# Where the eight r-gate weight tiles stand among the steps of the gated linear attention

## The chip, the cores and the metric

The kernel runs on one core of one Trainium2 chip. A core has a matmul engine (TensorE, called PE in the profile), VectorE (DVE), ScalarE (ACT), GpSimd (POOL) and SyncE (SP); each runs its own queue of instructions in order, and they wait for one another through semaphores. The metric is the device time of one execution in microseconds. The kernel before takes 2431.86 us (median of three runs, 2430.99 to 2433.17).

## The reference, cut to what matters

One layer of a hybrid decoder is computed for 592 tokens: 16 learned ones and 512 of a prompt, and 8 running sequences with 8 new tokens each. The part in question is the gated linear attention (GLA) and the gate `r` that multiplies its output:

```
xa, ga, q, k, v, r, gl, za, zb = split_in(hn @ w_in)
xc, conv_new = causal_conv(xa, conv_buf, conv_w, conv_b)
ha, h_new = rglru(xc, h0, ...)
o, S_new = gla_scan(qh, kh, vh, gh, S0, front)
o = rmsnorm(o, gla_norm_g).astype(x.dtype).reshape(B, T, GLA_HEADS * GLA_DV)
yb = o * jax.nn.silu(r)
m = jax.nn.sigmoid(za) * (ya @ w_pa) + jax.nn.sigmoid(zb) * (yb @ w_pb)
```

`r` is `hn` times a 1024 x 1024 piece of `w_in`. It depends on nothing of the attention, and is not needed until `yb`. After this layer part an expert retrieval (PEER) follows, which takes most of the kernel's time and has nothing to do with the change.

## The kernel before

A weight matrix is worked through in tiles of 128 output columns. `tile(n)` on PE calls `product` (L471 in the trace), 48 matmuls of 288 columns for one tile, in three parts: high weight times high activation, high times low, low times high. In the trace the 48 stand as 24 pairs. GpSimd makes the high and the low part of tile n (L418 and L421) once PE has finished tile n-2; two pairs of buffers serve all tiles, and SyncE loads the raw weights into four buffers ahead of that, with a copy of a piece of the expert table behind each load (L373, L378).

The order on each engine is written out by hand. The r gate has eight tiles, n = `N_R` to `N_R + 7`; I call them r0 to r7. They are not one stage: they are dealt out as fill between the steps of the attention, which have little matmul work and wait for VectorE. Three numbers at L297 say where each goes:

- `R_FIRST`: how many stand ahead of the chunk loop (L562 on PE, L874 on ACT). There PE has nothing else: VectorE and ScalarE are finishing the scaled queries and keys `qk` (DVE L1291, L1293), for which the first transposes of the chunk loop (PE L572) wait.
- `R_AT`: in which chunks of the prompt one stands (L575). The loop has five chunks. Each transposes its keys (L572), multiplies attention by values (L583) and, but for the first, state by queries (L586), and makes the update of the state (L592), which VectorE adds (DVE L1302).
- `R_BY`: ahead of which of the 8 running sequences one stands (L599). For each, numbered s = 0 to 7 here, PE multiplies its state by its queries (L605, 16 matmuls of 8 columns), waits for a masked copy of the keys (DVE L1354), and makes the state's update (L613, 8 matmuls of 256 columns), which VectorE adds (DVE L1360). ScalarE stores the new state (L911) and loads that of s + 4 into the same place (L869).

ScalarE takes each r tile out of PSUM with the function Silu (`to_dram`, L853) and stores it to memory (L855), at the same place in its own order.

Behind the last sequence VectorE finishes the attention's output and the first convolution (L1338, L1342), for which PE waits ahead of the first small gate matmuls (L627). From there eight rounds follow, one for each 128 channels of the recurrent branch: PE makes two tiles in each, while a chain of ScalarE and VectorE instructions (L930 to L945, L1377 to L1400) runs.

Of the kernel before, what the change touches and what calls it, by code (L numbers as in the profile page):

```python
# [105 lines left out]
def build(nc, xT, trunk, up, down, cols, masks, ident, reset, segmask, iota, wgl, wg, gates, keys, conv0, h0,  # L106
# [187 lines left out]
        return ps[:, 6 + m % 2, :].rearrange("p (t s e) -> p t s e", s=2, e=NK)  # L294


    R_FIRST, R_AT, R_BY = 2, (0, 1, 2, 3), (0, 3)  # L297
    assert R_FIRST + len(R_AT) + len(R_BY) == KT

    def xc(k):  # L300
# [1506 lines left out]
```

## Time and profile before

| what | value |
|---|---|
| median of three runs | 2431.86 us (2430.99 to 2433.17) |
| the profiled execution's own time | 2431.12 us |
| its span | 2429.3 us |
| mean granted TensorE clock | 0.971 of full speed |
| PE busy | 2309.2 us (95%) |
| DVE busy | 1552.3 us (64%) |
| POOL busy | 1177.8 us (48%) |
| ACT busy | 798.0 us (33%) |

How to read it: the busy shares are means over stages that have different limits. The stage of this change lies between 292 and 433 us of the span. The granted clock is 1.00 at 2.4 GHz and 0.50 at 1.2 GHz, and in this kernel's trace it has only these two levels; a value between them in a row is a stretch in which it changed. A matmul's row shows it too: a pair of L471 takes 0.43 us at the higher level and 0.68 us at the lower, and follows the one before after 0.27 or 0.48 us.

### The profile page before, as it was taken

Reading aid. Unit: us, or ns where it says so; the run is one execution under the profiler, and the core shown is the slowest. Engines: PE = TensorE matmul, PEld = TensorE weight load, DVE = VectorE, ACT = ScalarE, POOL = GpSimd, SP = SyncE. Lnnn points to the kernel's source line nnn. Section 1 sums busy time; section 2 is a strip of 40 time slices with the busy share of each in tenths; the row PEclk is TensorE's granted clock in tenths of the full one; section 3 lists DMA queues with packets and bytes.
Section 4 is the critical chain, followed back from the end, with each engine's and each line's share of the span. In section 5 each row is a group of like instructions: output and inputs, shape, how many; then the busy total and the mean of one; then the engine's idle time right before and its main releaser. Section 6 shows DMA issues by size and latency. Waiting matters only on the chain.

```text
span 2429.3 us, 42340 instructions
## 1 busy us (share of the span) xinstructions
PE 2309.2 (95%) x15340; PEld 2231.4 (92%) x15340; DVE 1552.3 (64%) x2889; ACT 798.0 (33%) x1433; POOL 1177.8 (48%) x710
## 2 busy tenths in 40 slices
PE   6999989887998999999999899999999999999997
PEld 6899989786997999999999899999999999999996
DVE  7423713774868149999600777777757777787777
ACT  3212410564112001111111666666633333333332
POOL 4444331333464346666655344444464565565652
PEclk9999996888999999999999899999999999999998
DMA  7344445335565346653333444444579999999973
GB/s 232 122 139 153 129 145 174 106 119 195 175 181 156 104 148 202 212 180 130 126 130 126 149 178 178 178 178 178 186 269 312 324 322 309 339 305 338 312 255 133
DMA packets 318702, 475.27 MB, mean 196 GB/s; under 512 B 18448, under 2 KB 229008, under 8 KB 314784
## 3 DMA queue, kind: packets, MB, share of 16 engines
q1 hardware_dynamic: 185536, 256.47, 33.0%
q10 hardware_dynamic: 110560, 150.56, 18.3%
q0 software_dynamic: 22528, 67.19, 7.8%
q8 instruction: 49, 0.80, 0.1%
q14 instruction: 29, 0.24, 0.0%
HBM read 392.75 MB, written 148.52 MB: 223 GB/s over the span
## 4 chain that ended last, share of the span: by engine, by line
PE 83%; DVE 8%; ACT 4%; issue 2%; ACTq 1%; DMA 1%; POOL 1%; SPq 0%; DVEq 0%; POOLq 0%
PE ps L471 50%; PE ps L730 25%; PE ps L703 2%; PE ps L613 1%; PE ps L662 1%; PE ps L558 1%; PE ps L605 1%; DVE rstd L1392 1%; DVE rr L1382 1%; ACT oh L1018 0%; ACT L853 0%; ACT L933 0%; DVE rstd L1381 0%; DMA w_raw<-in_trunk 0%; PE ps L645 0%
## 5 line engine op out<-in xcount | busy, mean ns | idle before, releaser
L418 POOL TENSOR_SCALAR w_hi<-w_raw 128x1024 fp32r<-128x1024 f32 x225 | 262.7, 1168 | 934.8 <-issue 695.2
L421 POOL TENSOR_TENSOR w_lo<-w_raw,w_hi 128x1024 fp32r<-128x1024 f32 x225 | 577.4, 2566 | 18.8
L471 PE MATMUL ps<-n_hi,w_hi 128*128 128x288 f32 x2048 | 438.1, 295 | 4.5 <-POOL w_lo L421 3.8
L471 PE MATMUL ps<-n_lo,w_hi 128*128 128x288 f32 x2048 | 438.5, 295 | 0.0
L471 PE MATMUL ps<-n_hi,w_lo 128*128 128x288 f32 x2048 | 437.8, 295 | 0.0
L730 PE MATMUL ps<-c_hi,w_lo 128*128 128x448 f32 x1024 | 371.7, 363 | 0.0
L730 PE MATMUL ps<-c_lo,w_hi 128*128 128x448 f32 x1024 | 371.1, 362 | 0.0
L730 PE MATMUL ps<-c_hi,w_hi 128*128 128x448 f32 x1024 | 368.9, 360 | 0.9 <-issue 0.8
L471 PEld LDWEIGHTS ps<-n_hi,w_hi 128*128 128x128 f32 x2048 | 325.7, 188 | 6.0 <-POOL w_lo L421 4.9
L471 PEld LDWEIGHTS ps<-n_hi,w_lo 128*128 128x128 f32 x2048 | 329.8, 188 | 0.0
L471 PEld LDWEIGHTS ps<-n_lo,w_hi 128*128 128x128 f32 x2048 | 328.9, 188 | 0.0
L434 POOL DMA_INDIRECT v_buf<-value_rows,v_idx x128 | 165.9, 1296 | 213.4 <-DVE v_sum L1673 181.5
L471 PE MATMUL ps<-h_hi,w_hi 128*128 128x288 f32 (+1 forms) x1024 | 228.9, 305 | 20.7 <-ACT ga L943 18.0
L1645 DVE TENSOR_TENSOR w_lo<-w_raw,w_hi 128x1024 fp32r<-128x1024 f32 x127 | 155.6, 1225 | 143.1 <-ACT w_hi L1069 143.1
L1069 ACT ACTIVATE w_hi<-w_raw 128x1024 fp32r<-128x1024 f32 x127 | 134.6, 1059 | 290.6 <-PE ps L730 287.6
L471 PE MATMUL ps<-h_lo,w_hi 128*128 128x288 f32 (+1 forms) x1024 | 224.5, 301 | 0.0
L471 PE MATMUL ps<-h_hi,w_lo 128*128 128x288 f32 (+1 forms) x1024 | 223.3, 300 | 0.0
L730 PEld LDWEIGHTS ps<-c_lo,w_hi 128*128 128x128 f32 x1024 | 192.2, 188 | 15.0
L730 PEld LDWEIGHTS ps<-c_hi,w_hi 128*128 128x128 f32 x1024 | 191.5, 187 | 14.9 <-issue 1.0
L730 PEld LDWEIGHTS ps<-c_hi,w_lo 128*128 128x128 f32 x1024 | 192.2, 188 | 10.0
L471 PEld LDWEIGHTS ps<-h_hi,w_hi 128*128 128x128 f32 x1024 | 169.2, 194 | 26.7 <-ACT ga L943 19.9
L440 POOL DMA_INDIRECT s_act<-act_scratch,a_idx x128 | 171.7, 1342 | 41.0 <-issue 38.7
(274 smaller groups left out, 3633.9 us busy)
## 6 DMA issues: line engine op xcount, KB each, us to landing
value_rows<-in_down SPq DMA_DIRECT2D x128, 512.0 KB, 5.2
w_raw<-in_up SPq DMA_DIRECT2D x128, 512.0 KB, 3.3
w_raw<-in_down SPq DMA_DIRECT2D x128, 512.0 KB, 6.5
w_raw<-in_trunk SPq DMA_DIRECT2D x96, 512.0 KB, 3.4
act_scratch<-ast ACTq DMA_DIRECT2D x128, 288.0 KB, 2.1
c_act<-act_scratch ACTq DMA_DIRECT2D x16, 1792.0 KB, 16.8
gate_scratch<-gst ACTq DMA_DIRECT2D x28, 1024.0 KB, 4.3
c_gate<-gate_scratch ACTq DMA_DIRECT2D x15, 1792.0 KB, 25.6
```

The source lines that it names most:

```text
L418: nc.gpsimd.tensor_scalar(w_hi[j % 2][:, :, :], w_raw[j][:, :, :], 1.0, 1.0, ALU.mult, ALU.mult).then_inc(w_hi_done, 1)
L421: nc.gpsimd.tensor_tensor(w_lo[j % 2][:, :, :], w_raw[j][:, :, :], f(w_hi[j % 2][:, :, :]), ALU.subtract).then_inc(w_split, 1)
L434: nc.gpsimd.indirect_dma_start(v_buf[m % VB][:, :], None, v_table, bass.IndirectOffsetOnAxis(ap=v_idx[:, m:m + 1], axis=0)).then_inc(v_in[ ...
L440: nc.gpsimd.indirect_dma_start(s_act[:, m:m + 1], None, a_table, bass.IndirectOffsetOnAxis(ap=a_idx[:, m:m + 1], axis=0)).then_inc(s_act_i ...
L471: last = nc.tensor.matmul(ps[:, 2 * p + a, 0:w], wt[:, k, :], act[:, k, t0 + a * w:t0 + (a + 1) * w], start=k == 0 and part == 0, stop=k = ...
L558: last = nc.tensor.matmul(ps[0:w, 4 + turn % 4, h * P:h * P + w], z[:, zk, c * P:c * P + w], z[:, h, c * P:c * P + w], start=True, stop=True)
L605: last = nc.tensor.matmul(ps[:, 4, g * 64 + s * DEC:g * 64 + (s + 1) * DEC], st_s[s % SB][:, h, d * P:(d + 1) * P], qk[:, h, t0:t0 + DEC], ...
L613: last = nc.tensor.matmul(ps[:, 7 - hp, (h % 2) * DV:(h % 2 + 1) * DV], k_seg[0:LAST, h * DK:(h + 1) * DK], v_nat[0:LAST, CT - 1, h * DV:( ...
L703: last = nc.tensor.matmul(ps[:, 6 + p % 2, t * 2 * P:(t + 1) * 2 * P], oh2[q][:, 2 * (p % 2) + t, :], oh1[q][:, 2 * (p % 2) + t, :, :].rea ...
L730: last = nc.tensor.matmul(ps[:, d, 0:TD], wt[:, k, :], rows[:, k, :], start=begin and k == 0 and part == 0, stop=end and k == KT - 1 and p ...
L1069: A(w_hi[j % 2][:, :, :], w_raw[j][:, :, :], ACT.Copy).then_inc(d_hi_done, 1)
L1645: V.tensor_tensor(w_lo[j % 2][:, :, :], w_raw[j][:, :, :], f(w_hi[j % 2][:, :, :]), ALU.subtract).then_inc(d_lo_done, 1)
```

## The change

The numbers move one r tile. Before, two stand ahead of the chunk loop, one in each of the chunks 0 to 3, and one each ahead of the sequences 0 and 3. Now one stands ahead of the loop, one in each of the chunks 0 to 3, and one each ahead of the sequences 0, 3 and 6. The tiles keep their order, so that every r tile from r1 on comes one place later, and r7 stands ahead of sequence 6. No instruction is added or removed on any engine.

```diff
@@ -294,7 +294,7 @@
         return ps[:, 6 + m % 2, :].rearrange("p (t s e) -> p t s e", s=2, e=NK)
 
 
-    R_FIRST, R_AT, R_BY = 2, (0, 1, 2, 3), (0, 3)
+    R_FIRST, R_AT, R_BY = 1, (0, 1, 2, 3), (0, 3, 6)
     assert R_FIRST + len(R_AT) + len(R_BY) == KT
 
     def xc(k):
```

PE ahead of the chunk loop and in its chunk 0, before the change. The first row ends tile r1, the L471 rows behind the transposes L572 begin tile r2 (of each tile three rows stand for 24), and L583 and L592 are chunk 0's own products.

```order
L471 MATMUL ps<-h_hi,w_lo_56 128x288 x2
L572 MATMUL ps<-idt,qk 128x128 x4
L471 MATMUL ps<-h_hi,w_hi_53 128x288 x2
L471 MATMUL ps<-h_lo,w_hi_53 128x288 x2
L471 MATMUL ps<-h_hi,w_lo_55 128x288 x2
...
L583 MATMUL ps<-attn,v_nat 128x128 x8
L592 MATMUL ps<-v_nat,k_nat 128x256 x4
```

The same place now. The first row ends tile r0, and the tile behind the transposes is r1.

```order
L471 MATMUL ps<-h_hi,w_lo_55 128x288 x2
L572 MATMUL ps<-idt,qk 128x128 x4
L471 MATMUL ps<-h_hi,w_hi_54 128x288 x2
L471 MATMUL ps<-h_lo,w_hi_54 128x288 x2
L471 MATMUL ps<-h_hi,w_lo_56 128x288 x2
...
L583 MATMUL ps<-attn,v_nat 128x128 x8
L592 MATMUL ps<-v_nat,k_nat 128x256 x4
```

What moved: one tile of 24 such rows less stands ahead of the transposes L572.

PE at the last sequences, before the change: state products L605 and updates L613 of the sequences 4 to 7 (the states lie in four buffers, `st_s_86` to `st_s_89`), and the gate matmuls L627.

```order
L605 MATMUL ps<-qk,st_s_86 128x8 x8
L613 MATMUL ps<-v_nat,k_seg 128x256 x4
L605 MATMUL ps<-qk,st_s_87 128x8 x8
L613 MATMUL ps<-v_nat,k_seg 128x256 x4
L605 MATMUL ps<-qk,st_s_88 128x8 x8
L613 MATMUL ps<-v_nat,k_seg 128x256 x4
L605 MATMUL ps<-qk,st_s_89 128x8 x8
L613 MATMUL ps<-v_nat,k_seg 128x256 x4
L627 MATMUL ps<-xc_108,gate_w 128x296 x4
```

The same place now, from sequence 5 on.

```order
L605 MATMUL ps<-qk,st_s_87 128x8 x8
L613 MATMUL ps<-v_nat,k_seg 128x256 x4
L471 MATMUL ps<-h_hi,w_hi_54 128x288 x2
L471 MATMUL ps<-h_lo,w_hi_54 128x288 x2
L471 MATMUL ps<-h_hi,w_lo_56 128x288 x2
...
L605 MATMUL ps<-qk,st_s_88 128x8 x8
L613 MATMUL ps<-v_nat,k_seg 128x256 x4
L605 MATMUL ps<-qk,st_s_89 128x8 x8
L613 MATMUL ps<-v_nat,k_seg 128x256 x4
L627 MATMUL ps<-xc_108,gate_w 128x296 x4
```

What moved: tile r7 stands ahead of sequence 6, with four sequence steps L605, L613, L605, L613 between it and the gates.

ScalarE at the same place now; the L853 and L855 rows are those that came here, and before the change the stores L911 of the sequences 5 and 6 followed each other.

```order
L869 DMA st_s_89<-in_gla 128x4x256
L911 DMA out_gla_s<-st_s_87 128x4x256
L853 ACTIVATE stg<-ps 128x576
L855 DMA sig_scratch<-stg 128x576
L911 DMA out_gla_s<-st_s_88 128x4x256
L899 ACTIVATE xc_108<-xpad,col 128x528
L901 ACTIVATE xc_108<-xpad,col 128x64
L911 DMA out_gla_s<-st_s_89 128x4x256
```

What moved: the evacuation of r7 and its store stand ahead of the store of sequence 6 and of the first tap of the convolution (L899, L901).

On VectorE, GpSimd and SyncE the order is the same in both kernels.

## Rows read from the trace of the kernel before

**Rows 1.** The page: its first line, and part 4 by engine.

```profile
span 2429.3 us, 42340 instructions
...
PE 83%; DVE 8%; ACT 4%; issue 2%; ACTq 1%; DMA 1%; POOL 1%; SPq 0%; DVEq 0%; POOLq 0%
```

**Rows 2.** Chain of waits into the chunk loop: start us, us, what.

```profile
300.23 2.67 DVE qk L1291
302.89 4.75 DVE qk L1293
...
307.78 0.63 PE ps L572 x4
308.40 6.38 PE ps L471 x48
```

**Rows 3.** Timeline of GpSimd's splits there: start, duration, operation [idle before].

```profile
299.38 1.05 POOL L418 TENSOR_SCALAR w_hi<-w_raw 128x1024 fp32r<-128x1024 f32 x1 [7.06 <-issue]
300.51 4.64 POOL L421 TENSOR_TENSOR w_lo<-w_raw,w_hi 128x1024 fp32r<-128x1024 f32 x1
305.75 2.79 POOL L418 TENSOR_SCALAR w_hi<-w_raw 128x1024 fp32r<-128x1024 f32 x1 [0.61 <-issue]
...
316.11 2.36 POOL L421 TENSOR_TENSOR w_lo<-w_raw,w_hi 128x1024 fp32r<-128x1024 f32 x1
```

**Rows 4.** Timeline of PE: the first matmuls after two of its waits.

```profile
307.78 0.63 PE L572 MATMUL ps<-idt,qk 128*128 128x128 f32 x4 [2.21 <-DVE qk L1293]
...
487.81 0.85 PE L471 MATMUL ps<-h_hi,w_hi 128*128 128x288 f32 x2 [5.72 <-ACT ga L943]
```

**Rows 5.** Half-microsecond windows: length, busy of five engines, granted clock, DMA share, GB/s.

```profile
308.00:308.50 0.50, 0.50 (x6) 0.50 (x5) 0.00 (x0) 0.06 (x1) 0.50 (x1) 1.00 0.85 222
484.50:485.00 0.50, 0.00 (x0) 0.00 (x0) 0.50 (x2) 0.00 (x0) 0.24 (x1) 0.88 0.00 0
491.50:492.00 0.50, 0.50 (x5) 0.50 (x4) 0.00 (x0) 0.50 (x1) 0.00 (x0) 0.79 0.00 0
526.00:526.50 0.50, 0.01 (x1) 0.01 (x1) 0.50 (x1) 0.44 (x1) 0.00 (x0) 0.50 0.77 227
532.50:533.00 0.50, 0.50 (x5) 0.50 (x5) 0.50 (x1) 0.50 (x2) 0.00 (x0) 0.83 0.00 0
```

**Rows 6.** Chain of waits over the sequences, and the first instruction of three rounds.

```profile
380.40 1.69 PE ps L605 x16
382.08 3.10 PE ps L613 x8
...
392.01 8.22 PE ps L471 x48
400.23 1.68 PE ps L605 x16
401.92 1.83 PE ps L613 x8
403.75 1.69 PE ps L605 x16
405.43 2.57 PE ps L613 x8
...
421.66 3.21 PE ps L605 x16
424.87 3.63 PE ps L613 x8
...
433.01 4.26 PE ps L627 x8
437.30 0.76 ACT rr L930
...
454.56 0.64 ACT rr L930
...
570.07 0.76 ACT rr L930
```

## The prediction

> **What bounds the kernel now.** I read the page's part 4 first: PE makes up 83% of the chain that ended last, VectorE 8% and ScalarE 4% [rows 1]. Such a mean says little about a stage of 140 us in a kernel of 2429, so I went to the two places where the change takes a tile away and puts one in, and asked at each what ends last.
>
> At the head of the chunk loop the chain of waits goes through VectorE: the two multiplications of `qk` (L1291, L1293) end at 302.90 and 307.64, and only then PE starts the transposes L572 at 307.78 [rows 2]. The timeline of PE says how long PE had been idle by then: 2.21 us [rows 4]. So the reader is to see that r0 and r1 lie wholly beside the work of ScalarE and VectorE, and end 2.21 us too soon.
>
> Over the running sequences the chain is PE's own without a gap: L605, L613 and the r tiles [rows 6]. What differs there between one sequence and the next is the clock. A sequence right behind an r tile takes 1.68 + 1.83 = 3.51 us; one without a tile near it takes 3.21 + 3.63 = 6.84 us [rows 6]. The clock is at 2.4 GHz behind the tile, and at 1.2 GHz once PE has done some 6 us of these small matmuls: the step of 2.57 us that starts at 405.43 lies between the two prices.
>
> **Tile r1 leaves the head: gain 0.** Its 6.38 us (the tile's length in [rows 2]) ran while PE had nothing else to do. With it gone PE is idle from about 299.2 instead of 305.6, for 2.21 + 6.38 = 8.6 us, and the transposes start when VectorE has finished, as before.
>
> Could VectorE finish sooner, since a GpSimd split leaves the place too? GpSimd splits a tile's weights when the tile two before it is finished. The split at 299.38 follows r0 and stays. The one at 305.75 follows r1 and moves into chunk 0. It took 2.79 us where the one of 299.38 took 1.05, and it ended right after L1293 did [rows 3]: it waited for VectorE, not VectorE for it. The reverse case is the split at 300.51, 4.64 us for what takes 2.36 elsewhere, which covers the first half of L1293 [rows 3]; that one stays. So the end of L1293 stays at 307.64. The bounds are 0 and a gain of 4.75 - 2.67 = 2.1 us (L1293 as short as L1291); I take 0.
>
> **The clock at the head: loss 2.1 us (1.8 to 3.1).** After 2.21 us of idling the clock was still 1.00 at 308 us [rows 5]. After 5.72 us it was not: it fell about 2.8 us into that wait, at 484.5 to 485.0, and PE, which started at 487.81, had it back only at 491.7 [rows 4, 5]. A wait of 8.6 us is longer than that one, so I count on transposes and the start of tile r1 at 1.2 GHz. The time at the low clock after a start is 3.9 us there, and 6.2 us in another round (start at 526.5, rise at 532.7 [rows 5]). Work at half the clock costs half of its time: 1.95 us and 3.1 us. A third measure is a whole tile that begins at the low clock, 8.22 us against 6.38 [rows 2, 6], 1.84 us more. I take 2.1, nearer to the two that agree.
>
> The Trainium skill ("TensorE: Matmul & The Clock Gate", Part 1: The HAM clock gate) says that the point at which the clock rises moves by about half a microsecond either way from run to run, as the first matmul happens to lie. The rows above show more, 3.9 and 6.2 us in one execution. By the page this term would be 1.7 to 2.2 us; by the rows it is 1.8 to 3.1, and those are the ends that I use.
>
> Chunk 0 has the same number of instructions as before, its evacuations on ScalarE too, and so have chunks 1 to 4. They only shift.
>
> **Tile r7 in front of sequence 6: loss 8.2 us.** PE has no gap there that could take it. The nearest row is the same tile in front of sequence 3, after one sequence that ran at the low clock: 8.22 us [rows 6]. If the clock rises late, as in the round of 532.7, it is 6.38 + 3.1 = 9.5; the lower end is 8.0.
>
> **What the tile gives back: 5.3 us (3.3 to 5.9).** Sequences 6 and 7 now stand behind a tile. Before, they take 2 x 6.84 = 13.7 us. Behind the tile of sequence 3 two sequences take 1.68 + 1.83 + 1.69 + 2.57 = 7.8 us, a gain of 5.9. Behind the one of sequence 0 the second sequence ends with 1.69 + 3.10 [rows 6], 0.5 more, so a gain of 5.4. If the clock falls before sequence 7 begins, only one sequence gains, 3.3. I take 5.3, close to the two observed cases.
>
> **Behind the last sequence: 0.** PE waits there from 428.5 to 433.0 for VectorE's last update and the taps of the convolution, and then runs L627 in 4.26 us at the low clock [rows 6]. By the pattern above the clock has fallen before sequence 7 ends, so L627 costs the same. ScalarE has r7 to evacuate and to store before the store of sequence 6 and the first tap; it does that while PE is in sequence 6, and the tap is only needed after sequence 7. The loads of the states 6 and 7 are issued ahead of r7's evacuation, and PE needs them later than before.
>
> The queues: GpSimd's split for the second tile of the rounds waits for the end of r7, which came at 400.2 [rows 6] and now comes at about 425. That is still some 12 us ahead of L627, and the split takes 3.4 us (1.05 and 2.36 [rows 3]). SyncE's loads come one tile later with it, with four buffers in hand. Both cost 0; without that cover up to 3.4 us would stand ahead of a round's second tile.
>
> **Sum.** 0 + 2.1 + 8.2 - 5.3 + 0 = +5.0 us. The profiled execution has 2431.12 us, its span 2429.3 and 1.8 outside; that gives 2436.1. The median of the runs shown lies 0.74 above the profiled one, so I predict 2436.9 us. The likeliest case's own range is +3.9 (1.8 + 8.0 - 5.9) to +7.3 (3.1 + 9.5 - 5.3).
>
> **The rivals.**
>
> *The clock falls sooner (slower still).* If it falls during sequence 6 or at its end, the tile gives back 3.3 instead of 5.3, and where it also rises late in front of r7, the tile costs 9.5: 3.1 + 9.5 - 3.3 = +9.3, about 2441. For it: the two low-clock stretches of 3.9 and 6.2 us show that the moment is not fixed to PE's work. Against it: both tiles among the sequences were followed by nearly 6 us of high clock. Chance 0.12.
>
> *The clock holds until the gates (about no change).* If the sequences behind r7 kept it up until L627, L627 would take half of 4.26 and the total would be 2.1 less: +2.9, 2434.8. Against it stands that PE idles 4.5 us before L627 and that the clock fell within two sequences both times. Chance 0.12.
>
> *The head was on the path after all.* If the transposes waited for PE's tile and not for VectorE, taking r1 away would gain up to 6.38 and the change would come out at -1.4 + the rest, 2431 to 2433, no change. PE's idle 2.21 us ahead of them speak against it. Chance 0.03.
>
> *The rounds fall into step (the faster side).* The eight rounds behind L627 start at different intervals: 17.3 us from 437.30 to 454.56, but 115.5 us for the next six, 19.3 on average [rows 6]. GpSimd's splits start when PE finishes a tile and collide with VectorE's chain. A rise of the clock at another moment in the first round shifts those splits, and each round that then runs like the first gains 2.0. To come out faster by more than 0.2% it must win back 5.0 + 4.9 = 9.9 us, so five of the six rounds must run clean: about 2427. What speaks against it is that long and short rounds follow each other after any start, since each round sets the place of the next. The same shift can go the other way and cost 2 us. Chance of the fast outcome 0.04.
>
> **How the numbers follow.** What a measurement of this kernel can tell from no change is about 0.2%, 4.9 us. The forecast holds 0.69: its centre is +5.0, so it lies half on each side of that bound, 0.36 slower and 0.33 unchanged. With the early fall (0.12, slower), the held clock (0.12, unchanged) and the head on the path (0.03, unchanged) and the rounds in step (0.04, faster) this gives slower 0.48, same 0.48, faster 0.04. The range that holds the time 8 times in 10 goes from 2433.7 (the held clock with the low end of the rest, 3.9 - 2.1 = +1.8) to 2440.8 (the early fall without its last half microsecond).
>
> **What would show it.** In the profile of the changed kernel the idle time of PE ahead of the first L572 is 8 to 9 us, and L1293 still ends near 307.6. The granted clock at the transposes is 0.50, and chunk 0's own products start 1.8 to 3.1 us later than 314.8. The tile in front of sequence 6 takes 8 to 9.5 us, the sequence behind it 3.5, the next 4 to 5. L627 starts about 5 us later than 433.0 and takes 4.3. Everything behind it is shifted by that much and otherwise alike. I am wrong if the clock is 1.00 at the first transposes (then 2 us less), if L1293 ends more than 1 us earlier, or if the time from the start of L627 to the last round changes by more than 2 us.

## The result, and the profile after

The changed kernel takes 2437.26 us (median of 19 runs, 2434.51 to 2443.83), the kernel before 2432.98 us in 19 runs of its own beside them (2430.51 to 2438.33). The ratio is 1.0020, with a 95% interval of 1.0013 to 1.0027: slower by 4.3 us by the medians, 3.2 to 6.6 by the interval. (A ratio here weighs all runs, so it is not quite that of the two medians.) The forecast was 2436.9. Among the runs of the experiments below one of e9 took 3241.31 us, in a slow state that no other run shows; it is left out of e9's median and ratio.

The profiled execution is not a typical one. It took 2443.83 us, the longest of the 19, with a span of 2442.0 us. Of the 12.7 us between the two spans only a part can be laid to the change's own steps, so I account for the 12.36 us of them that have come together by L627. First the head of the chunk loop, the chain of waits of the changed kernel (start us, us, what); it answers to [rows 2]:

```profile
301.59 2.67 DVE qk L1291
304.26 4.69 DVE qk L1293
...
309.08 1.09 PE ps L572 x4
310.17 7.80 PE ps L471 x48
317.97 1.78 PE ps L583 x16
```

The timeline of PE and of GpSimd at the same place, which answers to [rows 4] and [rows 3]:

```profile
309.08 1.09 PE L572 MATMUL ps<-idt,qk 128*128 128x128 f32 x4 [8.53 <-DVE qk L1293]
```

```profile
301.87 4.58 POOL L421 TENSOR_TENSOR w_lo<-w_raw,w_hi 128x1024 fp32r<-128x1024 f32 x1
318.15 1.04 POOL L418 TENSOR_SCALAR w_hi<-w_raw 128x1024 fp32r<-128x1024 f32 x1 [11.70 <-issue]
```

And the half-microsecond windows in which the clock fell and rose there (the granted clock is the third number from the end, as in [rows 5]):

```profile
303.00:303.50 0.50, 0.00 (x0) 0.00 (x0) 0.50 (x1) 0.50 (x1) 0.50 (x1) 0.55 0.04 12
...
313.00:313.50 0.50, 0.50 (x5) 0.50 (x4) 0.00 (x0) 0.00 (x0) 0.00 (x0) 0.71 0.00 0
```

PE idles 8.53 us. VectorE's L1293 takes 4.69 us (4.75 before), although GpSimd's next split is gone from there to 318.15. The clock falls at 303.0, while PE idles, and is back at 313.3. Transposes and r1 take 8.89 us together instead of 7.01. Over the sequences the chain reads, in answer to [rows 6]:

```profile
372.41 9.12 PE ps L471 x48
381.53 1.68 PE ps L605 x16
383.21 1.83 PE ps L613 x8
385.04 3.17 PE ps L605 x16
388.21 3.61 PE ps L613 x8
...
398.65 7.92 PE ps L471 x48
...
421.60 8.34 PE ps L471 x48
429.94 1.68 PE ps L605 x16
431.62 2.39 PE ps L613 x8
434.02 3.21 PE ps L605 x16
437.23 3.63 PE ps L613 x8
...
445.37 4.30 PE ps L627 x8
449.69 0.76 ACT rr L930
...
582.44 0.75 ACT rr L930
```

L627 starts 12.36 us later than in [rows 6] (445.37 against 433.01), and the last round 12.37 us later (582.44 against 570.07): the rounds themselves are unchanged. The 12.36 us are:

| where | us | from |
|---|---|---|
| ahead of L1291, where both kernels do the same work | 1.4 | 301.59 - 300.23 |
| the clock at the head | 1.9 | 8.89 - 7.01 |
| the rest of the chunks, mainly the products of chunk 4 | 0.5 | the same instructions, the clock falls sooner among them |
| r5 and the sequences 0 and 1, in which the change moves nothing | 2.9 | 9.12 + 10.29, before 8.20 + 8.31 |
| r6 and the sequences 3 and 4 | 0.1 | |
| r7 ahead of sequence 6, and the sequences 6 and 7 | 5.6 | 8.34 + 10.91 - 13.65 |

Some 5 us of this (1.4, 0.5, 2.9 and 0.1) lie where the change moves no work; the second profile of the same program, e4 below, does not show them, so I take them for chance. In the last row, r7 costs 8.34 us, and the sequences 6 and 7 give back only 2.7 of their 13.65 us: the clock fell before sequence 6 was over, at 432.75, as the window shows.

```profile
432.50:433.00 0.50, 0.50 (x4) 0.39 (x3) 0.30 (x1) 0.00 (x0) 0.50 (x1) 0.75 0.00 0
```

### The profile page after: what moved, and what is told of

The parts are those of the page before. It is cut to its first block, busy times and chain, and to the rows that moved or that the text cites. A ratio compares the mean times of both kernels' runs of the same rounds, so it can differ in the third digit from the quotient of the medians.

```text
span 2442.0 us, 42340 instructions
## 1 busy us (share of the span) xinstructions
PE 2313.5 (95%) x15340; PEld 2235.4 (92%) x15340; DVE 1552.1 (64%) x2889; ACT 797.6 (33%) x1433; POOL 1173.2 (48%) x710
## 4 chain that ended last, share of the span: by engine, by line
PE 82%; DVE 9%; ACT 4%; issue 2%; ACTq 1%; POOL 0%; DMA 0%; DVEq 0%; POOLq 0%
PE ps L471 50%; PE ps L730 25%; PE ps L703 2%; PE ps L613 1%; PE ps L662 1%; PE ps L558 1%; PE ps L605 1%; DVE rstd L1392 1%; DVE rr L1382 1%; DVE rstd L1381 1%; ACT oh L1018 0%; PE ps L583 0%; ACT L853 0%; PE ps L645 0%; ACT L933 0%
## 5 line engine op out<-in xcount | busy, mean ns | idle before, releaser
L471 PE MATMUL ps<-n_hi,w_hi 128*128 128x288 f32 x2048 | 438.1, 295 | 4.5 <-POOL w_lo L421 3.8
L471 PE MATMUL ps<-n_lo,w_hi 128*128 128x288 f32 x2048 | 438.4, 295 | 0.0
L471 PE MATMUL ps<-n_hi,w_lo 128*128 128x288 f32 x2048 | 437.8, 295 | 0.0
L471 PEld LDWEIGHTS ps<-n_hi,w_hi 128*128 128x128 f32 x2048 | 325.7, 188 | 6.0 <-POOL w_lo L421 4.9
L471 PEld LDWEIGHTS ps<-n_hi,w_lo 128*128 128x128 f32 x2048 | 329.7, 188 | 0.0
L471 PEld LDWEIGHTS ps<-n_lo,w_hi 128*128 128x128 f32 x2048 | 328.9, 188 | 0.0
L471 PE MATMUL ps<-h_hi,w_hi 128*128 128x288 f32 (+1 forms) x1024 | 231.3, 308 | 21.3 <-ACT ga L943 19.3
L471 PE MATMUL ps<-h_lo,w_hi 128*128 128x288 f32 (+1 forms) x1024 | 226.1, 303 | 0.0
L471 PE MATMUL ps<-h_hi,w_lo 128*128 128x288 f32 (+1 forms) x1024 | 224.5, 301 | 0.0
L471 PEld LDWEIGHTS ps<-h_hi,w_hi 128*128 128x128 f32 x1024 | 171.2, 196 | 27.6 <-ACT ga L943 21.6
```

Of the source, the lines that this page charges most:

```text
L471: last = nc.tensor.matmul(ps[:, 2 * p + a, 0:w], wt[:, k, :], act[:, k, t0 + a * w:t0 + (a + 1) * w], start=k == 0 and part == 0, stop=k = ...
```

## The experiments

They ran in three groups (e1 to e4, e5 to e8, e9 to e12), each beside its own runs of the kernel before on the same chip. The table has the medians, and the ratio of the runs to those of the kernel before with its 95% interval.

| kernel | us | before | ratio |
|---|---|---|---|
| e1 head filled, 26 fillers | 2441.93 | 2432.68 | 1.0035 (1.0022 to 1.0047) |
| e2 26 fillers ahead of sequence 6 | 2448.18 | 2432.68 | 1.0060 (1.0048 to 1.0072) |
| e3 numbers 2, (0, 1, 2, 3), (0, 6) | 2433.31 | 2432.68 | 1.0003 (0.9994 to 1.0012) |
| e4 the changed kernel again | 2437.69 | 2432.68 | 1.0026 (1.0015 to 1.0037) |
| e5 head filled, 13 fillers | 2438.59 | 2432.22 | 1.0023 (1.0014 to 1.0031) |
| e6 13 fillers ahead of sequence 6 | 2436.59 | 2432.22 | 1.0016 (1.0007 to 1.0025) |
| e7 chunk 3's tile in chunk 4 | 2432.08 | 2432.22 | 0.9996 (0.9987 to 1.0005) |
| e8 sequence 3's tile behind sequence 7 | 2431.78 | 2432.22 | 0.9998 (0.9989 to 1.0006) |
| e9 e7 and e8 together | 2429.79 | 2433.78 | 0.9987 (0.9978 to 0.9996) |
| e10 sums L645 one tile later | 2432.83 | 2433.78 | 0.9995 (0.9986 to 1.0003) |
| e11 e9 and e10 together | 2430.11 | 2433.78 | 0.9983 (0.9974 to 0.9992) |
| e12 the changed kernel and e10 | 2437.15 | 2433.78 | 1.0012 (1.0003 to 1.0021) |

The theory was that of the prediction: the tile gains nothing by leaving the head, the idle head costs its clock, and the tile costs its time ahead of sequence 6 less what the clock gives back. The rivals are named with each.

**The changed kernel again (e4).** No edit.

> The changed kernel itself, on the same chip as the others. Both theories: +4.3 us on the kernel before, give or take 1. Its profile shows once more where the clock rises and falls: head +1.9 us, the place of r7 +3 to +6.

Its median is 5.0 us above the kernel before. Its profile has a span of 2432.5 us, 9.5 less than the other profile of the same program. The chain of waits at the head and at the last sequences:

```profile
307.74 1.09 PE ps L572 x4
308.83 7.23 PE ps L471 x48
316.06 1.78 PE ps L583 x16
...
414.62 7.20 PE ps L471 x48
421.82 1.68 PE ps L605 x16
423.50 1.83 PE ps L613 x8
425.33 1.89 PE ps L605 x16
427.23 3.63 PE ps L613 x8
...
435.37 4.30 PE ps L627 x8
```

The head costs 8.32 - 7.01 = 1.3 us. The tile costs 7.20 + 9.03 - 13.65 = 2.6 us. L627 starts only 2.4 us later than in [rows 6], because the 1.3 us of the head were gone again before the sequences: r5 began at 368.23, 0.46 us sooner than in the kernel before.

**The place among the sequences (e3).**

```diff
-    R_FIRST, R_AT, R_BY = 2, (0, 1, 2, 3), (0, 3)
+    R_FIRST, R_AT, R_BY = 2, (0, 1, 2, 3), (0, 6)
```

> The numbers 2, (0, 1, 2, 3), (0, 6): the head and the chunks as before, and r7 ahead of sequence 6 instead of 3. Theory (place among the sequences doesn't matter, the number of tiles there does): within 1 us of the kernel before. Rival (sequence 6 is a bad place, since L627's stage follows and GpSimd's split for it comes late): +3 us or more.

It is 0.6 us above the kernel before, and the interval goes from 1.5 us below to 2.9 above. Within that, sequence 6 is as good a place as 3, and GpSimd's late split and the gates behind it cost nothing. What is left to cost something in the change is the third tile among the sequences, or the second that the head has lost.

**A filler ahead of sequence 6 (e2, e6).** It puts only work there and leaves the tiles alone.

```diff
+            def filler(p, freed, count=26):
+                pe.wait_ge(pair_free[p], freed)
+                for q in range(count):
+                    nc.tensor.matmul(ps[:, 2 * p + q % 2, 0:HO], ones[:, :], x[:, q % KT, META:META + HO],
+                                     start=True, stop=True)
...
+                if s == 6:
+                    filler(0, 21)
                 pe.wait_ge(gla_in[s % SB], 16 * (s // SB + 1))
```

> The kernel before with the same 26 filler matmuls ahead of sequence 6 and no tile moved. Theory: the filler costs what r7 cost there, 6.3 us of work and 1.5 to 3 us for the low clock at its beginning, and gives back 3 to 6 us on the sequences 6 and 7: +3 us on the kernel before (+2 to +5.5), and the head is as in the kernel before. Rival (a sequence behind a tile is quick for another reason than the clock, such as the pair of buffers or the evacuation): nothing is given back, +8 us.

It cost 15.5 us. Most of the miss has a plain reason: each of these full 32-bit matmuls stands in the trace as two, 52 for 26, and the filler took 14.78 us instead of 8. In its profile the filler and the two sequences behind it take 25.4 us, 11.7 more than the two alone at the low clock; the other 4 us stay open. e6 has `count=13`.

> The kernel before with 13 filler matmuls (26 passes, 6.3 us at the high clock) ahead of sequence 6. Theory: the low clock at its start makes it 7 to 9 us, the sequences 6 and 7 give back 2.7 to 5.9: +2.5 to +5 on the kernel before, nearest to +3. Rival (only a real tile makes the sequences behind it quick): +8 us. With both this and the filled head near +3, two tiles' worth of effects (head 1.5, sequences 3) add up to the change's +4.3 to +5.

It cost 4.4 us (1.7 to 6.1 by the interval). The chain of waits of e6 at the filler (L502; the lines behind it have moved, and the L605 and L613 of the kernel before are L614 and L622 here):

```profile
414.47 7.59 PE ps L502 x26
422.06 1.68 PE ps L614 x16
423.75 1.83 PE ps L622 x8
425.58 1.69 PE ps L614 x16
427.26 3.58 PE ps L622 x8
```

The sequences behind it give back 4.87 us, so the filler costs 2.7 us net in this profile. L627 starts 2.4 us later than in the kernel before; the span is 5.1 us longer, and most of the other 2.7 us lie behind the last round, where nothing was changed. A filler that nothing reads does what the tile does, so neither the tile's buffers nor its evacuation make the sequences behind it quick; the dense work does, and the granted clock goes with it. That rival, +8, is out. A filler that is only added, with the head and all tiles as they were, costs as much as the whole change: the loss can come from the sequences alone.

**The head filled (e1, e5).** The same filler in the changed kernel, between r0 and the transposes.

```diff
+            filler(1, 17)
             pe.wait_ge(a_copied, turn)
             pe.wait_ge(qe_done, 2)
```

> The changed kernel with 26 filler matmuls (288 columns each, into a bank that nothing reads) between r0 and the first transposes, where PE idled 8.53 us; at the high clock they take about 6.3 us, so some 2.2 us of idling are left, as in the kernel before. Theory (the head costs only its clock): VectorE's L1293 still ends at about the same time, the transposes take 0.63 us instead of 1.09 and tile r1 6.4 instead of 7.8, and the kernel is 1.9 to 2.1 us faster than the changed one, about +2.3 us on the kernel before. Rival (the wait itself costs, or the loss lies elsewhere): no difference from the changed kernel, about +4.3.

e1 failed like e2: its 52 matmuls of the trace took 12.61 us and ended 4.2 us behind VectorE, and the kernel came out 9.3 us above the kernel before, 4 to 5 above the changed one. It only shows that work beyond the end of L1293 is paid in full. e5 has 13 fillers.

> The changed kernel with 13 filler matmuls at the head instead of 26: each of the first filler's matmuls went through PE twice, 52 passes in 12.6 us, so that it ended 4.2 us after VectorE. 26 passes take 6.3 us and end some 2 us ahead of it. Theory (the head costs its clock and nothing else): transposes and r1 together take 7.0 us instead of the 8.3 to 8.9 of the two profiles of the changed kernel, except where the clock falls in the 2 us that are left; about 1.3 to 1.9 us faster than the changed kernel, +2.5 to +3.5 on the kernel before. Rival (the head's clock is worth nothing to the whole): no difference from the changed kernel, +4.5.

In its profile the head is as meant: transposes and r1 take 0.63 + 6.34 us, and PE idles 2.23 us (the timeline; L580 and L1301 are the L572 and L1293 of the kernel before):

```profile
308.02 0.63 PE L580 MATMUL ps<-idt,qk 128*128 128x128 f32 x4 [2.23 <-DVE qk L1301]
```

But its median is 6.4 us above the kernel before, against 4.3 and 5.0 for the changed kernel, so no gain is seen. By intervals the two are not apart, and a gain of 1 us can't be told. The experiment does not show the head's term in the whole time, and no run takes a tile from the head without putting one among the sequences. So I looked at what the same head does in the other profiles.

**What the profiles of all kernels say of the two terms.** e2 has two tiles at the head, as the kernel before. Its PE timeline (L579 and L1302 are the L572 and L1293 of the kernel before):

```profile
308.99 0.63 PE L579 MATMUL ps<-idt,qk 128*128 128x128 f32 x4 [2.21 <-DVE qk L1302]
```

Its chain of waits, and its window of half a microsecond a little later:

```profile
308.99 0.63 PE ps L579 x4
309.62 7.88 PE ps L471 x48
```

```profile
309.50:310.00 0.50, 0.50 (x6) 0.50 (x5) 0.00 (x0) 0.34 (x1) 0.42 (x2) 0.71 0.84 225
```

The same wait of 2.21 us as in [rows 4], and here the clock does fall, when PE is already at work again: 8.51 us instead of 7.01. Of the nine profiled kernels with two tiles at the head the clock was lost in four (e2, e6, e7, e10: 8.43 to 8.51 us; in e6 and e7 it fell just before PE began again) and in five not (6.96 to 7.01); their mean is 7.64. With one tile at the head, three profiles have 8.32, 8.51 and 8.89, mean 8.57. So at the head itself the clock costs the change about 0.9 us on average of these profiles, not the 2.1 of the forecast.

Even that need not reach the sequences. Chunk 4 has small matmuls too, and the clock falls among them, at an instruction that differs from profile to profile. In e4, e6 and e12, all of which lost the clock at the head, the fall comes late: the products take 3.50 us and the update L592 3.1 to 3.4. In the other profiles with this order of chunks they take 4.8 to 5.4 and 3.71. Of the kernel before and of e4:

```profile
364.98 3.71 PE ps L592 x8
```

```profile
364.89 3.35 PE ps L592 x8
```

From the end of L1293 to the start of r5, with the same work between, the six profiles with two tiles at the head and this order of chunks have 60.5, 61.1, 61.2, 61.3, 62.8 and 62.9 us, mean 61.6. The three of the changed kernels have 60.5, 60.6 and 63.5 (e12, e4, and the first profile), mean 61.5. Over this stretch the change costs nothing on average, as far as nine profiles tell; three values that spread over 3 us fix their mean to 1 us at best. e5, with its head filled, has 60.9. That fits a filled head that shows no gain.

For the other term there are 30 r tiles ahead of a sequence with two sequences behind them, in all profiles together. Tile plus two sequences less 13.65 us comes out at 2.3 to 2.9 us for 24 of them (mean 2.65), and at 5.6 to 5.9 for six (mean 5.7), with nothing between. In the six, the clock fell before the first sequence was over or as the second began, so that only the first gained. The mean over all is 3.26. In the profile of the changed kernel two of three were dear, in e4 none: that is 6 of the 9.5 us between these two profiles. One tile more that can be dear may also widen the spread of single runs, 9.3 us for the changed kernel's 19 and 7.8 for those before.

The mean of 3.3 us takes it that a tile is as often dear in one kernel as in another. The profiles don't say so: five of the six dear tiles stand in the five profiles with one r tile at the head (of 15), one in the other nine (of 15). Counted by kernel, the tiles among the sequences cost 9.9 us in the mean of the three profiles with the change's order (the first, e4, e12) and 5.3 in the six that have two such tiles, a difference of 4.6. Whether the order makes tiles dear or chance put them there, so few profiles can't tell.

With the head at 0 to 0.9 us and r7 at 3.3, the sum is +3.3 to +4.2 us; by kernel, with nothing for the head, it is +4.6. Measured were 4.3 (3.2 to 6.6). From the end of L1293 to the start of L627 directly, the change's three profiles take 136.4, 127.8 and 127.4 us, and the kernel before, e3 and e10, with two tiles at the head and two among the sequences, 125.4, 125.7 and 127.2: 4.4 us between the means.

**Better places (e7, e8, e9).**

```diff
-    R_FIRST, R_AT, R_BY = 2, (0, 1, 2, 3), (0, 3)
+    R_FIRST, R_AT, R_BY = 2, (0, 1, 2, 4), (0, 3)
```

> The numbers 2, (0, 1, 2, 4), (0, 3): the tile of chunk 3 goes to chunk 4, before whose products the clock falls in the kernel before. Theory (what counts is which work lies behind a tile): the tile takes 6.4 us in both places, chunk 4's products and its state update no longer run at the low clock (3.71 us for the update becomes 1.9, the products gain 1 to 1.5), and r5 begins at the high clock or soon rises: 2 to 5 us faster than the kernel before. Rival (chunk 3 without a tile waits for ScalarE's copy of the keys and for VectorE, and loses the clock instead): no gain, or up to 3 us slower.

No gain is measured, and the interval (3.2 us faster to 1.2 slower) leaves room for the low end of the expectation only. In its profile the products of chunk 4 take 3.5 us instead of 4.8 and its update 3.28 instead of 3.71, 1.8 us in all, but its head fell into the low clock, and r5 took 8.36 against 8.20. The expectation of 2 to 5 us was too high: it counted on r5 at the high clock.

```diff
             for s in range(NSEQ):
                 ...
+            tile(N_R + KT - 1)
             pe.wait_ge(s_done, 2 * (CT + NSEQ))
...
                     first_tap(k + 1)
+                if k == 0:
+                    to_dram(N_R + KT - 1, KT + KT - 1, ACT.Silu)
```

(`R_BY` is (0,) here.)

> The tile of sequence 3 goes behind sequence 7, into PE's 4.5 us wait for VectorE before L627; ScalarE evacuates it after the first tap of k = 1. Theory: the tile costs 8.2 - 4.5 = 3.7 us there, L627 runs at the high clock and gives 2.1 back, +1.6 us; ahead of sequence 3 it cost 8.2 - 5.9 = 2.3 to 2.9: the kernel is 0.7 to 1.3 us faster than before, which is hard to tell from none. Rival (L627 is late and its chain with it, as the evacuation stands in ScalarE's chain): 2 to 4 us slower.

0.4 us faster by the medians, not to be told from none. The chain of waits (L854 and L933 are the L853 and L930 of the kernel before):

```profile
426.12 8.00 PE ps L471 x48
...
434.15 0.66 ACT stg L854
...
435.20 1.28 ACT L933
...
436.50 0.75 ACT rr L933
```

The rounds begin at 436.50 instead of 437.30. The rival has a part in it: behind the tile the chain goes through ScalarE's evacuation, and 2.4 us pass from the tile's end to the first round.

> Chunk 3's tile in chunk 4 and sequence 3's tile behind sequence 7, together. Theory (each saves only the low-clock part of the work behind it: 1.8 and 0.6 us in the profiles of the two alone): 2 to 2.5 us faster than the kernel before. Rival (whatever a place saves, the clock's chance takes back elsewhere): within 1 us of it, as either alone.

Both together are 4.0 us faster than the kernel before by the medians and 1 to 5 us by the interval, for an expected 2 to 2.5, and so beat both kernels. The chain of waits at chunk 4's update and r5, the tile behind sequence 7, and the start of the rounds (the L930 of the kernel before is L933 here):

```profile
364.88 1.98 PE ps L592 x8
366.86 7.99 PE ps L471 x48
...
424.28 8.11 PE ps L471 x48
...
434.77 0.76 ACT rr L933
```

With one tile less among the sequences, chunk 4's update at the high clock for most of its length (3.71 us before), and PE's wait for VectorE's taps filled, the rounds begin 2.5 us sooner than in [rows 6], although VectorE's L1293 ended 1.3 us later in this profile; counted from the end of L1293 they begin 3.8 us sooner. How much each of the three is worth was not taken apart.

**A longer wait elsewhere (e10, e11, e12).** In the kernel before, PE idles 10.08 us ahead of the first sums L645, at 599.10, for ScalarE, which is issuing stores. A whole tile of w_pa stands behind them.

```diff
-                if m < HEADS:
-                    h = m
+                if 0 < m <= HEADS:
+                    h = m - 1
```

> The kernel before with one other change: the small sums of the attention's squares (L645), for which PE idles 10.08 us ahead of its second tile of w_pa, stand behind that second tile and each later one a tile later. Theory (filling a wait is worth its whole length only where it is on the chain and something ready stands behind it): GpSimd has that tile's weights split at 592.7, the tile runs from there to 599.1 in the idle time, and all behind it comes 6.4 us sooner; with part of the clock's loss gone too, 6 to 8 us faster. Rival (VectorE's and ScalarE's chain for the sums bounds the stage, L645 at 599 sets it): no gain.

Only 0.9 us by the medians, and no difference by the interval: the theory of 6 to 8 us fell, and the rival, no gain, came. The tile does run in the wait, and the wait shrinks to 4.26 us in PE's timeline. Then the chain changes hands. From the chain of waits of e10:

```profile
594.12 19.22 DMA sr<-sig_scratch
...
613.43 4.12 DVE o L1423 x2
...
618.22 3.67 DVE rstd L1415
...
646.37 0.68 DVE mix L1408
647.09 52.99 PE ps L471 x382
```

From 594 to 647 the load of the r gates and then VectorE's normalisation (a reciprocal of 3.7 us for each head) end last, where before PE's own tiles did. They had been close behind: in the kernel before VectorE's timeline has only 0.82 us of idle time a head. PE's gain of a tile turned into slack.

> Both places of the tiles and the sums one tile later. Theory (the stages are in series and independent): the sum of the two, 8 to 10 us faster than the kernel before. Rival (the gains overlap): no better than the sums alone.

> The changed kernel with the sums one tile later. Theory: +4.3 to +5 of the change and -6 to -8 of the sums, that is 1 to 4 us faster than the kernel before and 4 to 5 us slower than the kernel before with the sums moved. Rival (the change's loss is taken up by the wait ahead of L645): as fast as that one.

e11 is 3.7 us faster than the kernel before, which is e9's gain and no more. Its theory of 8 to 10 us fell; its rival, no better than the sums alone, did not come either (0.9 for e10): the sums add nothing to the places. e12 is 3.4 us above the kernel before and 4.3 above e10: the change costs there what it costs on the kernel before, as its theory had it, and is not taken up by that wait. The 1 to 4 us by which e12 was to beat the kernel before fell with e10's. The sums' wait adds nothing to the question of the r tiles.

## Why the prediction was right

The time came out at 2437.26 against 2436.9, and +4.3 us against +5.0. Step by step:

- *Tile r1 gains nothing at the head*: right, in the profiles. PE idled 8.53 us for a forecast of 8.6, and L1293 ended at the same distance from L1291. That the split which left the place had waited for VectorE, and not VectorE for it, held: L1293 4.69 us against 4.75 [rows 2].
- *The clock at the head, 2.1 us*: the mechanism is right, but the term is too large, and is the step that was mis-sized. The loss itself was 1.3, 1.5 and 1.9 us against the kernel before's profile. But that profile was one of the lucky ones, and I took its 1.00 at 308 us [rows 5] for what a wait of 2.21 us always does. In four of nine profiles the same wait lost 1.4 to 1.5 us. Net 0.9 at the head, and about 0 by the time that r5 starts: that the chunks "only shift" did not hold either, since chunk 4's products and update took 8.5 us in the kernel before, 6.9 in e4 and 9.1 in the first profile.
- *Tile r7 costs 8.2 us and gives back 5.3*: net 2.9 forecast, 3.3 measured as a mean over 30 tiles and 2.65 in the usual case, but 4.6 when the change's three profiles are set against the six with two tiles. The tile alone took 6.9 to 9.1 us in these profiles. The sequence behind r7 was to take 3.5 us and the next 4 to 5: they took 4.1 and 6.8 in the first profile, 3.5 and 5.5 in e4.
- *The clock falls sooner*: the rival was a case of its own, with a chance of 0.12. The profiles show it as a part of the usual case instead: one tile in five is followed by it and costs 3 us more, which raises the mean. It was the case in the profiled execution, whose L627 came 12.4 us later for a forecast of about 5; the longest of 19 runs, it says little of the median.
- *The clock holds until the gates*: L627 took 3.9 to 4.3 us wherever the last sequence stood ahead of it. Out.
- *The rounds fall into step*: the time from the first round to the last was 132.8 us in the kernel before and 132.7 in the changed one. Out.
- *The head was on the path*: out by the idle 8.53 us. (By its own -1.4 it was a time of 2430.5, not 2431 to 2433. The upper end of the range, 2440.8, should likewise be 2440.7. Neither moves the forecast.)

The two errors, 1.2 to 2.1 us too much at the head and 0.4 to 1.7 too little among the sequences, partly cancel. So the mechanism and the sign were foreseen, and that the sum came within 1 us is in part luck. The sums from the profiles, +3.3 to +4.6, lie within the interval; how they divide stays open.

That dense work alone, without the tile's buffers and evacuation, makes the sequences behind it quick is shown by e6, and the granted clock changes with it. That the place among the sequences does not matter is shown by e3, to within 3 us. e9 is the test from the other side: with one tile less ahead of the sequences and chunk 4's small matmuls behind a tile, the kernel gains. What the head's clock is worth in the whole time no timed experiment shows; 0 to 0.9 us rests on the profiles alone, and they are few. One tile at the head and the eighth anywhere but among the sequences would show it, and was not run.

## What to carry to other kernels

A tile that runs in another engine's shadow is free, and the same tile anywhere on the path is not; before a filler is moved, look for how much of its present place is idle time, and how much of the new one. Where a stage has only small matmuls, a dense tile ahead of them can buy back more than half of its own cost through the clock, as it did here in 24 of 30 cases. So it is judged with what stands behind it, and over many profiles: a single one can show a lucky clock. A long wait is worth its length only if nothing else ends just as late; ask for the next chain before filling it.

## What the runs showed of the hardware

- A wait of 2.21 us between dense work was followed by a fall of the clock in four of nine profiles and not in the other five. In e2 it fell 0.7 us after work had begun again (work from 308.99, fall at 309.7).
- The time at 1.2 GHz after PE starts again ran from 2.8 us (e4, 307.74 to 310.6) to 6.2 us [rows 5].
- A PE that is busy all the time can stand at 1.2 GHz. In e9 it was busy for all of the 30 us from 390 to 420 with the small matmuls of the sequences, at a granted clock of 0.50. The fall came 2.7 us (e5) to 6.1 us (kernel before) after the last dense tile.
- A dense tile and the two sequences of small matmuls behind it took 16.0 to 16.5 us or 19.3 to 19.5 us in 30 cases, and nothing between, although the tile alone varied from 6.9 to 9.1 us.
- A matmul of plain 32-bit operands (`ones` by `x`, 288 columns) stands in the trace as two of 0.24 us each at the high clock; one of the kernel's own type for products takes 0.13 us (a pair of L471 every 0.27).
